# The compression MLP of a sparse-attention layer: w1 as the stationary side of its first matmul, both groups' tokens streaming

## The edit

In `cw` the sides swap: 128 hidden units of w1 are the stationary side, and the tokens of both groups (2 x 31 or 2 x 32 columns, every 16th element of `csrc`) stream. The result has the units on the partitions. One `csrc` tile holds both groups. The bias has one value for each partition; the bias term of `pe` is a matmul of one column, in block 0 alone. ScalarE applies gelu with the bias straight from PSUM into `hidT`, in two activations for each of k and v, so that the vector add, the transposes and the copies go. In the list of the work a `cw` step has weight 2 in place of 4, and the steps that went have none.

```diff
...
     w["w1"] = f(inp["cmp_w1"][0].reshape(2, 16, 2, 64, 256).transpose(0, 2, 3, 1, 4).reshape(2, 128, 16, 256))
     w["w2"] = f(inp["cmp_w2"][0].reshape(2, 2, 128, 64).transpose(2, 0, 1, 3))
     w["pe"] = f(inp["cmp_pe"][0].reshape(2, 16, 2, 64).transpose(2, 3, 0, 1).reshape(128, 2, 16))
-    w["b1"] = f(inp["cmp_b1"][0])
+    w["b1"] = f(inp["cmp_b1"][0].reshape(2, 2, 128).transpose(2, 0, 1))
     w["b2"] = f(inp["cmp_b2"][0])
     for nm in ("ffn1_norm_g", "mix_norm_g", "ffn2_norm_g", "final_norm_g"):
         w[nm] = f(inp[nm][0].reshape(8, 128).T)
...
 
     def cw(kv):
         for pc in range(4):
-            G.append((4, [("cw", b, kv, pc)]))
-
-    def hidden(kv, g):
-        G.append((0.5, [("hadd", b, kv, g), ("hg", b, kv, g)]))
-
-    def turned(kv, g):
-        G.append((0.5, [("htr", b, kv, g), ("hcp", b, kv, g)]))
+            G.append((2, [("cw", b, kv, pc)]))
+        G[-1][1].append(("hg", b, kv))
 
     def gm(ci):
         G.append((2, [("gmm", b, ci), ("gadd", b, ci)]))
...
     pj(8, "cs")
     pj(9, "cs")
     cw(0)
-    hidden(0, 0)
     pj(0, "u")
-    turned(0, 0)
-    hidden(0, 1)
     pj(1, "u")
-    turned(0, 1)
     pj(2, "u")
     G.append((1, [("kc", b), ("kc32", b), ("kcs", b)]))
     pj(3, "u")
     G.append((1, [("kbd", b), ("kln", b), ("kct", b)]))
     cw(1)
-    hidden(1, 0)
-    gm(0)
-    gm(1)
-    turned(1, 0)
-    hidden(1, 1)
-    gm(2)
-    gm(3)
-    turned(1, 1)
+    for ci in range(4):
+        gm(ci)
     G.append((0.5, [("vm", b, 0), ("vc", b, 0)]))
     G.append((0.5, [("vm", b, 1), ("vc", b, 1)]))
     return G
...
     Vs = sb("Vs", [128, 2, 32, 65], BF16)
     Vw = sb("Vw", [128, 2, 8, 65], BF16)
 
-    csrc = [[sb("csrc%d%d" % (kv, g), [128, 16 + TB], BF16) for g in range(2)] for kv in range(2)]
+    csrc = [sb("csrc%d" % kv, [128, 2, 16 + TB], BF16) for kv in range(2)]
     kcT = [sb("kcT%d" % g, [128, 256], BF16) for g in range(2)]
     hidT = sb("hidT", [128, 2, 2, 2, 256], BF16)
     VCF = sb("VCF", [128, 2, 2, 128], BF16)
...
     WsT = sb("WsT", [128, 8, 128], BF16)
     bT = sb("bT", [128, 4, 128], F32)
     gvrow = sb("gvrow", [128, 512], F32)
-    hbias = sb("hbias", [128, 2, 256], F32)
+    hbias = sb("hbias", [128, 2, 2], F32)
     b2row = sb("b2row", [128, 64], F32)
     b2col = sb("b2col", [128, 1], F32)
     w2sb = sb("w2sb", [128, 2, 2, 64], BF16)
...
             n0, n = ncmp(b)
             base = 16 * n0 - (b * TB - 16)
             if pc == 0:
-                claim(("cw", b, kv, 0), "Z", "hadd", b, kv, 0)
-                claim(("cw", b, kv, 1), "Z", "hadd", b, kv, 1)
+                for ch in range(2):
+                    claim(("cw", b, kv, ch), "Z", "hg", b, kv)
                 if b == 0:
                     claim(("hb", kv), "Z", "hbias", kv)
                 q.wait_ge(*S["cs"].at(b, 8 + kv))
+                if (b, kv) == (0, 0):
+                    q.wait_ge(*S["cpl"].all())
             q.wait_ge(*landed(("cw", b, kv, pc)))
             wt = w4(USE_INDEX["cw", b, kv, pc])
-            if b == 0:
-                for jj in range(4):
-                    j = 4 * pc + jj
-                    mm = pe.matmul(psb[bank_of["hb", kv]][:, 0:256], lhsT=pesb[:, kv, j:j + 1].to_broadcast([128, 128]),
-                                   rhs=wt[:, jj, :], start=j == 0, stop=j == 15)
-                if pc == 3:
-                    mm.then_inc(*S["hbmm"].up(kv))
             for jj in range(4):
                 j = 4 * pc + jj
-                for g in range(2):
-                    at = base + 2 * j
-                    mm = pe.matmul(psb[bank_of["cw", b, kv, g]][0:n, 0:256], lhsT=csrc[kv][g][:, at:at + 16 * (n - 1) + 1:16],
-                                   rhs=wt[:, jj, :], start=j == 0, stop=j == 15)
+                at = base + 2 * j
+                for ch in range(2):
+                    unit = wt[:, jj, 128 * ch:128 * ch + 128]
+                    if b == 0:
+                        hb = pe.matmul(psb[bank_of["hb", kv]][:, ch:ch + 1], lhsT=unit, rhs=pesb[:, kv, j:j + 1],
+                                       start=j == 0 and ch == 0, stop=False, skip_group_check=True)
+                    mm = pe.matmul(psb[bank_of["cw", b, kv, ch]][:, 0:2 * n].rearrange("p (g n) -> p g n", g=2), lhsT=unit,
+                                   rhs=csrc[kv][:, :, at:at + 16 * (n - 1) + 1:16], start=j == 0, stop=j == 15)
+            if b == 0 and pc == 3:
+                hb.then_inc(*S["hbmm"].up(kv))
             mm.then_inc(*S["cw"].up(b, kv, pc))
-
-        def htr(b, kv, g):
-            n0, n = ncmp(b)
-            claim(("htr", b, kv, g), "Z", "hcp", b, kv, g)
-            q.wait_ge(*S["hg"].at(b, kv, g))
-            for ch in range(2):
-                mm = pe.matmul(psb[bank_of["htr", b, kv, g]][:, 32 * ch:32 * ch + n], lhsT=hidb[:, 128 * ch:128 * ch + 128],
-                               rhs=ident[:, 0:n], start=True, stop=True, skip_group_check=True)
-            mm.then_inc(*S["htr"].up(b, kv, g))
 
         def kc(b):
             n0, n = ncmp(b)
             claim(("kc", b), "Z", "kc32", b)
-            q.wait_ge(*S["hcp"].at(b, 0, 1))
+            q.wait_ge(*S["hg"].at(b, 0))
             for g in range(2):
                 for ch in range(2):
                     mm = pe.matmul(psb[bank_of["kc", b]][64 * g:64 * g + 64, 0:n], lhsT=w2sb[:, 0, ch, :], rhs=hidT[:, 0, g, ch, n0:n0 + n],
...
         def vm(b, g):
             claim(("vm", b, g), "Z", "vc", b, g)
             bank = psb[bank_of["vm", b, g]]
-            q.wait_ge(*S["hcp"].at(b, 1, 1))
+            q.wait_ge(*S["hg"].at(b, 1))
             for i, nt in enumerate(vcf_tiles(b)):
                 for ch in range(2):
                     mm = pe.matmul(bank[:, 64 * i:64 * i + 64], lhsT=hidT[:, 1, g, ch, 128 * nt:128 * nt + 128], rhs=w2sb[:, 1, ch, :],
...
                 mm = pe.matmul(psb[bank_of["om", b, d]][:, :], lhsT=wt[:, k, :], rhs=yT[:, k, :], start=k == 0, stop=k == 7)
             mm.then_inc(*S["om"].up(b, d))
 
-        walk(dict(tab=tab, ones=ones, gate=gate, up=up, dn=dn, pj=pj, bd=bd, pvt=pv_tokens, pv=pv, pr=pr, gmm=gmm, cw=cw, htr=htr, kc=kc,
+        walk(dict(tab=tab, ones=ones, gate=gate, up=up, dn=dn, pj=pj, bd=bd, pvt=pv_tokens, pv=pv, pr=pr, gmm=gmm, cw=cw, kc=kc,
                   kbd=kbd, vm=vm, sc=sc, nst=nst, ytr=ytr, om=om))
 
 
...
                 q.wait_ge(*S["memset"].all())
             for g in range(2):
                 own = psb[bank_of["pj", b, j]][64 * g:64 * g + 64, :]
-                act.copy(out=csrc[j - 8][g][0:64, 16:16 + TB], in_=own)
-                op = act.copy(out=csrc[j - 8][g][64:128, 15:15 + TB], in_=own)
+                act.copy(out=csrc[j - 8][0:64, g, 16:16 + TB], in_=own)
+                op = act.copy(out=csrc[j - 8][64:128, g, 15:15 + TB], in_=own)
             op.then_inc(*S["cs"].up(b, j))
 
         def u(b, j):
...
             q.wait_ge(*S["vln"].at(b))
             act.activation(out=vsum[:, 4:8], in_=vsum[:, 4:8], func=AF.Exp, scale=-0.5).then_inc(*S["vex"].up(b))
 
-        def hg(b, kv, g):
+        def hg(b, kv):
             n0, n = ncmp(b)
-            q.wait_ge(*S["hadd"].at(b, kv, g))
-            if (b, kv, g) != (0, 0, 0):
-                q.wait_ge(*(S["htr"].at(b, kv, 0) if g else S["htr"].at(b, 0, 1) if kv else S["htr"].at(b - 1, 1, 1)))
-            act.activation(out=hidb[0:n, :], in_=hid32[0:n, :], func=AF.Gelu_apprx_tanh).then_inc(*S["hg"].up(b, kv, g))
-
-        def hcp(b, kv, g):
-            n0, n = ncmp(b)
-            q.wait_ge(*S["htr"].at(b, kv, g))
-            if (b, kv, g) == (0, 0, 0):
+            if b == 0:
                 q.wait_ge(*S["memset"].all())
-            act.copy(out=hidT[:, kv, g, :, n0:n0 + n],
-                     in_=psb[bank_of["htr", b, kv, g]][:, 0:64].rearrange("p (c n) -> p c n", c=2)[:, :, 0:n]).then_inc(*S["hcp"].up(b, kv, g))
+                q.wait_ge(*S["hbias"].at(kv))
+            q.wait_ge(*S["cw"].at(b, kv, 3))
+            for ch in range(2):
+                op = act.activation(out=hidT[:, kv, :, ch, n0:n0 + n],
+                                    in_=psb[bank_of["cw", b, kv, ch]][:, 0:2 * n].rearrange("p (g n) -> p g n", g=2),
+                                    func=AF.Gelu_apprx_tanh, bias=hbias[:, kv, ch:ch + 1])
+            op.then_inc(*S["hg"].up(b, kv))
 
         def kcs(b):
             n0, n = ncmp(b)
...
             act.copy(out=yT[:, 4:8, 128 * ci:128 * ci + 128],
                      in_=psb[bank_of["ytr", c]][:, :].rearrange("p (a q) -> p a q", a=4)).then_inc(*S["yc"].up(c))
 
-        walk(dict(tab=tab, tabl=tabl, sq=sq, ln=ln, rt=rt, th=tanh, cs=cs, u=u, qsq=qsq, qk=qk, vg=vg, vw=vw, vrs=vrs, hg=hg, hcp=hcp,
+        walk(dict(tab=tab, tabl=tabl, sq=sq, ln=ln, rt=rt, th=tanh, cs=cs, u=u, qsq=qsq, qk=qk, vg=vg, vw=vw, vrs=vrs, hg=hg,
                   kcs=kcs, kln=kln, ex=ex, qm=qm, yc=yc))
 
 
...
             v.memset(impb[:, 0:1], 1e6).then_inc(*S["memset"].up("impb"))
             for i in range(2):
```

(29 more changed lines are left out.)

## The computation

```python
def compress(kv, pe, w1, b1, w2, b2):
    """kv: (B,G,T,dh) -> overlapping blocks (len CMP_LEN, stride CMP_STRIDE) -> MLP -> (B,G,NC,dh)."""
    ...
    blocks = (blocks + pe).reshape(bsz, g, n_cmp, CMP_LEN * dh)
    return jax.nn.gelu(blocks @ w1 + b1) @ w2 + b2

h = rms_norm(x, mix_norm_g[l])
proj = h @ w_in[l]
z_a, q, k_c, v_c, k_s, v_s, k_w, v_w, g = jnp.split(proj, SPLIT_OFFSETS, axis=-1)
# compress() runs on k_c and on v_c; its results are the keys and values of the compressed branch
```

## The kernel as it stood

| what | value |
|---|---|
| time, median of 3 runs | 3322.78 us |
| the profiled execution's own time | 3324.1 us |
| span of its slowest core (core 6) | 3322.6 us |
| TensorE matmul busy | 3058.5 us, 92% |
| VectorE busy | 1291.9 us, 39% |
| ScalarE busy | 1626.3 us, 49% |
| chain that ended last, TensorE | 78% |
| chain that ended last, DMA / ScalarE / VectorE | 7% / 6% / 3% |
| line 816 (first layer) in that chain | 2% |
| granted TensorE clock, core 6, mean | 0.984 |

### One profiled run, no edit

One profiled execution on the slowest core, in us unless ns is written; L12 is line 12 of the kernel. 1 busy time (PEld: TensorE's weight loads), 2 busy tenths in 40 slices (PEclk: granted clock), 3 DMA queues, 4 the chain that ended last, 5 costly groups with the idle time before them and its releaser, 6 DMA issues.

```text
span 3322.6 us, 59172 instructions; the slowest of 8 cores (3296.8 to 3322.6 us)
## 1 busy us (share of the span) xinstructions
PE 3058.5 (92%) x19200; PEld 1501.4 (45%) x19578; DVE 1291.9 (39%) x2863; ACT 1626.3 (49%) x2867; POOL 232.1 (7%) x440
## 2 busy tenths in 40 slices
PE   4978999999779999999999999989999899899998
PEld 1434444444334544444444544445444455455533
DVE  3345343544224443442534424334243332433242
ACT  1243342445125552465426664277642777577731
POOL 2311222001110000010000100000000000000000
PEclk9999999999889999999999999999999999999999
DMA  8999999447993435443452443524345232322244
GB/s 160 167 170 212 214 161 172 115 146 166 214 194 106 136 112 162 122 133 100 139 147 84 130 122 117 156 71 120 105 119 155 68 98 76 120 62 66 70 140 130
DMA packets 236433, 436.67 MB, mean 131 GB/s; under 512 B 29259, under 2 KB 52043, under 8 KB 234860
## 3 DMA queue, kind: packets, MB, share of 16 engines
q1 hardware_dynamic: 176172, 317.59, 32.6%
q0 software_dynamic: 56256, 112.05, 19.6%
q10 hardware_dynamic: 3712, 3.21, 0.3%
HBM read 455.07 MB, written 62.44 MB: 156 GB/s over the span
## 4 chain that ended last, share of the span: by engine, by line
PE 78%; DMA 7%; ACT 6%; issue 4%; DVE 3%; SPq 1%; POOL 0%; ACTq 0%; DVEq 0%; another core or an unknown queue 0%; POOLq 0%
PE psb L719 16%; PE psb L742 16%; PE psb L729 16%; PE psb L876 9%; PE psb L902 5%; PE psb L878 4%; PE psb L756 3%; PE psb L928 3%; PE psb L816 2%; ACT PT L1096 2%; DMA W<-wu 2%; DMA W<-wd 2%; DMA W<-scr_w 1%; PE psb L708 1%; PE psb L772 1%
## 5 line engine op out<-in xcount | busy, mean ns | idle before, releaser
L1096 ACT ACTIVATE PT<-psb 128x512 bf16<-128x512 f32 x1452 | 845.8, 597 | 375.8 <-PE psb L876 191.0
L719 PE MATMUL psb<-hF,W 128*128 128x512 bf16 x2731 | 749.3, 384 | 34.1 <-DVE hF L1160 26.4
L729 PE MATMUL psb<-hF,W 128*128 128x512 bf16 x2743 | 741.8, 381 | 12.4 <-DVE th L1166 4.5
L742 PE MATMUL psb<-actT,W 128*128 128x512 bf16 x2727 | 697.2, 381 | 7.5 <-issue 2.2
L1166 DVE SCALAR_TENSOR_TENSOR th<-th,psb 128x512 f32<-128x512 f32 x352 | 241.5, 686 | 633.1 <-ACT th L1002 632.5
L1002 ACT ACTIVATE th<-psb 128x512 f32<-128x512 f32 x352 | 210.1, 597 | 544.0 <-PE psb L719 535.2
L876 PE MATMUL psb<-QS,KS 128*128 128x512 bf16 x993 | 377.8, 381 | 36.8 <-ACT PT L1096 35.0
L719 PEld LDWEIGHTS psb<-hF,W 128*128 128x128 bf16 x2816 | 256.7, 98 | 290.2 <-issue 53.9
L902 PEld LDWEIGHTS psb<-Vs,PT 128*128 128x128 bf16 x4224 | 268.2, 98 | 246.0 <-issue 11.5
L729 PEld LDWEIGHTS psb<-hF,W 128*128 128x128 bf16 x2816 | 254.8, 98 | 254.9 <-issue 19.0
L742 PEld LDWEIGHTS psb<-actT,W 128*128 128x128 bf16 x2816 | 252.8, 98 | 243.7 <-issue 8.0
(11 more groups left out here) (159 smaller groups left out, 2530.1 us busy)
## 6 DMA issues: line engine op xcount, KB each, us to landing
W<-scr_wg SPq DMA_DIRECT2D x264, 256.0 KB, 2.8
W<-scr_wu SPq DMA_DIRECT2D x264, 256.0 KB, 2.8
W<-scr_wd SPq DMA_DIRECT2D x192, 256.0 KB, 2.7
W<-wg POOLq DMA_DIRECT2D x88, 256.0 KB, 7.9
W<-wu POOLq DMA_DIRECT2D x88, 256.0 KB, 8.3
W<-scr_wd SPq DMA_DIRECT2D x96, 192.0 KB, 2.4
W<-scr_wfm SPq DMA_DIRECT2D x72, 256.0 KB, 3.8
W<-wd POOLq DMA_DIRECT2D x64, 256.0 KB, 10.8
```

What stands on the lines that cost most here:

```text
L719: mm = pe.matmul(psb[bank_of["gate", n, f]][:, :], lhsT=wt[:, k, :], rhs=hF[:, k, :], start=k == 0, stop=k == 7)
L729: mm = pe.matmul(psb[bank_of["up", n, f]][:, :], lhsT=wt[:, k, :], rhs=hF[:, k, :], start=k == 0, stop=k == 7)
L742: mm = pe.matmul(psb[bank_of["dn", n, d]][:, :], lhsT=wt[:, f - 8 * s, :], rhs=actT[:, f, :], start=f == 0, stop=f == NF - 1)
L1096: act.activation(out=PT[t % 4][:, :], in_=psb[bank_of["sc", t]][:, :], func=AF.Exp, scale=0.125).then_inc(*S["ex"].up(t))
```

## Measured

The kernel needs nearly the same time, 0.45% less.

The changed kernel takes 3310.07 us (median of 7 runs), the kernel before 3322.78 us. The ratio is 0.9955 with a 95% interval of 0.9943 to 0.9968, so about 15 us were gained, and the time lies inside the range of the prediction. In a second measurement, where the kernel before took 3315.47 us, the changed kernel took 3302.31 us, a ratio of 0.9957 (0.9939 to 0.9975).

The account below looks back on a forecast made before the run. The prediction took TensorE, busy for 92% of the span, to bound the kernel. First layer, transposes and bias matmuls summed to 28 us saved, less some 3 us in block 2, giving 3298 us, range 3266 to 3328 us.

Parts of the forecast that it names:

- 13 us in the first layer: First-layer matmuls streaming 64 columns, not 256: 13 us saved, the middle between 33 us saved and 8 us lost.
- 13 us for the transposes: Transposes between the two layers go, with 6.7 us of busy time and about 6 us of idle time ahead.
- 3 us for the bias term of block 0: Narrow bias matmuls of block 0 were to give some 3 us.
- stretch bound by DMA: Block 2, 28.2 us idle for compression weights: savings there only lengthen the wait; some 3 us taken off the sum.
- The estimate of 1.7 ns for a strided column: First layer's streamed side, step of 16 elements: about 1.7 ns a column, so 64 columns cost about 110 ns.
- the 136 ns of a matmul before: First layer before the change, outside the wait for weights: 4.36 us for 32 matmuls, or 136 ns each.
- off the path: Work that ScalarE and VectorE lose was taken to be off the path; no saving was given for it.
- The way to slower: First layer's strided stream costs twice the strided load: 71 us more, less 16 us, about 3378 us; over 2% slower 0.03.

## Looking back

### Why the prediction held in its range and was wrong in its terms

The prediction summed a saving of about 28 us (13 us in the first layer, 13 us for the transposes, 3 us for the bias term of block 0), less 3 us for a stretch bound by DMA, and gave 3298 us with a range of 3266 to 3328 us. Measured were 3310 us, some 15 us gained (ratio 0.9955). By the stages from a block's last token projection to its first attention scores, in traces of one execution each, 15.9 us were gained: 10.2 us in blocks 0 and 7, where no feed-forward pass stands beside the compression, and 5.8 us in blocks 3 to 6.

- **Main causes: two of about the same size, and the sum had one of them.** In blocks 0 and 7 TensorE's wait for the steps between the two layers (bias add, gelu, transpose, copy) fell from 9.8 us to 2.7 us. In blocks 3 to 6 the stationary loads of the first layer became as wide as those around them, and each of their 32 pieces of 8 matmuls got 0.2 us shorter, 6.3 us in all. Some 3.5 us more came from block 0, where the bias term and the first layer together take TensorE less time.
- **What the sum lacked: the width of the stationary load.** Before, each piece of 8 first-layer matmuls loaded 31 or 32 columns, between feed-forward matmuls that load 128. In the trace the first narrow load started without any lead over its own matmul, and so did the first full load behind the piece; a piece with its edges cost 1.12 us, and 0.92 us after the change, whose loads fill 128 columns. Shown by two runs of the kernel before that differ in this alone: with 31 or 32 tokens loaded in a row the time did not move (ratio 1.0009, 0.9996 to 1.0022), with 128 loaded in a row it fell by 0.3% (ratio 0.9972, 0.9961 to 0.9983), and a piece took 0.87 us where the narrow one took 1.07 us. The Trainium skill, in "TensorEngine Tiling (Array Packing)", section Key Properties, says that changing the tiling mode drains TensorE. The profile lists the narrow loads as 128*32 and the others as 128*128, and the delay at both edges fits such a drain; that the width of a load is a change of mode, no run here shows.
- **The term that failed: 13 us saved in the first layer by streaming 64 columns in place of 256.** It was the middle between 71 ns for a matmul (from a matmul of 65 contiguous columns) and 150 ns (110 ns for 64 strided columns, and the load on top). From one matmul to the next inside a piece it is 115 ns, against 117 ns before, so the quarter of the columns bought nearly nothing. The estimate of 1.7 ns for a strided column was right: 115 ns / 64 is 1.8 ns. What was wrong was to add the load, which is hidden, to take a mean of two prices when the rows bore out one, and to read the 136 ns of a matmul before (busy time divided by the count) as the price of its columns: 117 ns were, and the rest stood at the edges. That the edges of the pieces gave a part of these 13 us in another way is luck. With the tokens streamed one after another, all else the same (the kernel then multiplies the wrong tokens), 8 matmuls took 0.24 us, 30 ns each, and the kernel some 32 us less than the changed one (ratio 0.9861, 0.9847 to 0.9874, against 0.9957): this is what the step of 16 elements costs the changed kernel.
- **The same fact, from the page.** The Trainium skill, in "SBUF — State Buffer", section "Door 1: The DMA port swizzle", says that SBUF has lines of 16 bytes and that an access pays a penalty when it crosses into a new line, so that bf16 can step 8 elements for free. The step here is 16 elements, and the streamed side agrees: 115 ns against 30 ns. On the loaded side the step lengthened the load (141 ns on the mean, 100 ns without) and not the kernel.
- **The transposes: 13 us forecast, some 5 to 9.5 us measured.** The forecast took their busy time, 6.7 us, and the idle time ahead of them, 6 us. The idle time went, and with it the waits for the bias add and the copy, which the forecast had called off the path. The busy time was not their price. Taken out of the kernel before, transposes and copies gave 3.7 us in block 0, 3.9 us in block 7 and 0.4 to 0.6 us in each of blocks 3 to 6; put back into the changed kernel they cost 1.5, 2.7 and 0.2 us (all by stages of one trace each; the ratios to the kernel before, 0.9989 with 0.9960 to 1.0017, and 0.9973 with 0.9963 to 0.9983, are too wide to settle it). By busy time a transpose took 104 ns; the 8 of a block, put back, lengthened the stages of blocks 3 to 6 by 0.17 us on the mean, or 21 ns each.
- **The bias term of block 0: 3 us forecast, about right.** From load to load, first layer and bias together took 12.5 us in that block before (8.15 and 4.37 us) and 9.0 us after. The matmuls of the two alternate after the change, so the trace does not part them, and a share of it is the width of the load, which alone shortened the stage of block 0 from 37.0 to 35.3 us.
- **The stretch bound by DMA: right.** It was to save nothing, since the matmuls' gain would go into the wait. In the stage of block 2 TensorE waited for weights as long as before, 29.5 us and 28.7 us on the mean of the eight cores (23.7 to 37.0 and 26.3 to 33.5 us); the stage went from 176.2 to 174.6 us, and that of block 1 from 140.3 to 142.1 us.
- **The way to slower** (a strided stream at twice the price of the strided load, 274 ns) did not come: 115 ns.
- **What went against the gain:** the new weights of the list. The pieces and the transposes together should have given 1.7 to 2.0 us in each of blocks 3 to 6, and 1.45 us came. TensorE's wait for VectorE ahead of the feed-forward's up matmuls grew from 4.5 to 7.5 us over the kernel; with the old weights of the list it was 4.5 us again and these stages were 0.5 us shorter, though the kernel's time did not differ (ratio 0.9960, 0.9947 to 0.9974).

### What to carry to other kernels

When sides of a matmul are swapped, count what each side reads by its step: here a strided operand cost next to nothing when it was loaded, behind a stream of 256 columns, and 85 ns a matmul when it was streamed. Small matmuls mixed into a stream of large ones should load the full 128 columns where they can, since here a narrow load between full ones cost 0.1 us at either edge; read it from the weight loads in the timeline, by whether they start ahead of their matmuls. Where no large matmuls stand beside a chain of small steps, count TensorE's wait for every step of the chain, those of ScalarE and VectorE too. And price a short matmul by the distance between the starts in a running queue, not by its busy time divided by the count, as the text on busy time ahead of the prediction has it: that quotient holds the tail of the last matmul once for every group (8 matmuls of a piece are busy for 1.10 us and delay the next by 0.93 us).

### What the runs showed of the hardware

- Streamed columns with a step of 16 bf16 elements take 1.8 ns each (115 ns for 64), without a step 30 ns / 64 = 0.47 ns each; a load with that step takes 141 ns for 32 columns, without it 100 ns.
- The strided stream does not follow TensorE's clock. From start to start inside the pieces, the strided matmul of 64 columns took 117 ns (median) where the granted clock was at the 1.2 GHz level and 117 ns at the 2.4 GHz level. Without the step it was 53 and 29 ns, and the 256 columns of the kernel before took 213 and 109 ns.
- A load of 32 columns behind matmuls with full loads starts without a lead over its own matmul, where a full load starts 0.21 us ahead, and so does a full load behind the narrow ones: about 0.2 us for each piece (1.07 us with narrow loads in a row, 0.87 us with full ones).
